# Six slots in place of five for the weight halves of the heads; the last expert's rows added by a one-hot product on TensorE

## What was changed

The ring of the heads has six slots; which half a split or a load waits for follows from that. The masks' landing and the gates' storing share a semaphore. The last expert's rows are not sent to the accumulator: a one-hot matrix (token number equal to the expert's token) is made by VectorE, TensorE multiplies it with the rows for each tile of 128 tokens, and VectorE adds the product to the tile as loaded. The load of the accumulator waits for the transfers of the fifteen other experts.

```diff
@@ -637,13 +637,17 @@
 
 
     TASKS = ["q0", "q1", "a0", "a1", "b0", "b1", "c", "v0", "v1", "vc", "g0", "g1"]
-    RING = 5
+    RING = 6
     HALF, QUARTER = P // 2, P // 4
     SMALL_TILES = range(1, 6)
 
     LAST_USE = ["q1", "c", "c", "vc", "g1"]
     FILL = [name for name in TASKS if name not in ("c", "vc")]
     assert len(FILL) == 2 * NFILL
+
+    def last_user(n):
+
+        return n - RING if n >= RING else max(m for m in range(HALVES) if m % RING == n)
 
     def fill_steps(name):
 
@@ -695,10 +699,9 @@
         ps_w = psum("w", [P, NC, P])
 
         s_raw = first["landed"] + [sem(f"w_landed{i}") for i in range(2, RING)]
-        s_mask = sem("masks_landed")
         s_out = sem("out_stored")
         s_zero = sem("constants_set")
-        s_fill = sem("gates_stored")
+        s_fill = sem("masks_landed_gates_stored")
 
         pe_z = Steps(ctx, nc, "h_pe_z", TASKS)
         act_z = Steps(ctx, nc, "h_act_z", TASKS)
@@ -726,7 +729,7 @@
         @block.sync
         def _(sp):
 
-            sp.dma_start(masks_wide, dram["masks"]).then_inc(s_mask, 16)
+            sp.dma_start(masks_wide, dram["masks"]).then_inc(s_fill, 16)
 
             def load_weights(g, lo=0):
                 for n in range(lo, HALVES):
@@ -736,8 +739,7 @@
                         at = sp.snap(BLOCKS[n // 2] + g * P)
                     k0 = (n % 2) * (KT // 2)
 
-                    before = n - RING
-                    sp.wait_ge(pool_w.sem, pool_w.after(g, f"tail{before}") if before >= 0 else pool_w.after(g - 1, f"tail{before + HALVES}"))
+                    sp.wait_ge(pool_w.sem, pool_w.after(g if n >= RING else g - 1, f"tail{last_user(n)}"))
                     sp.dma_start(w_raw[n % RING], w_in[:, k0:k0 + KT // 2, bass.ds(at, P)]).then_inc(s_raw[n % RING], 16)
 
             load_weights(0, 2)
@@ -755,11 +757,9 @@
 
             def split(g, n):
                 slot = n % RING
-                pool.wait_ge(s_raw[slot], 32 * g + 16 * (n // RING + 1))
-
-                before = n - RING
-                pool.wait_ge(pe_z.sem, pe_z.after(g, LAST_USE[before // 2]) if before >= 0
-                             else pe_z.after(g - 1, LAST_USE[(before + HALVES) // 2]))
+                pool.wait_ge(s_raw[slot], 16 * len(range(slot, HALVES, RING)) * g + 16 * (n // RING + 1))
+
+                pool.wait_ge(pe_z.sem, pe_z.after(g if n >= RING else g - 1, LAST_USE[last_user(n) // 2]))
                 pool.tensor_tensor(w_head[slot], w_raw[slot], zeros[:, 0:1].unsqueeze(2).broadcast_to([P, KT // 2, P]), ALU.add).then_inc(pool_w.sem, 1)
                 pool.wait_ge(pool_w.sem, pool_w.after(g, f"head{n}"))
                 pool.tensor_tensor(w_tail[slot], w_raw[slot], w_head[slot].bitcast(F32), ALU.subtract).then_inc(pool_w.sem, 1)
@@ -1054,7 +1054,7 @@
             head(NH - 1, None)
             store(NH - 1)
             act.wait_ge(s_out, 16 * (NH + 1))
-            act.wait_ge(s_fill, 16 * len(FILL))
+            act.wait_ge(s_fill, 16 * (1 + len(FILL)))
 
         @block.vector
         def _(v):
@@ -1062,7 +1062,7 @@
             v.sem_inc(v_r.sem, v_r.credit)
             v.sem_inc(v_p.sem, v_p.credit)
             v.wait_ge(s_zero, 3)
-            v.wait_ge(s_mask, 16)
+            v.wait_ge(s_fill, 16)
             v.tensor_copy(masks[:], masks_wide).then_inc(s_zero, 1)
             v.wait_ge(s_zero, 4)
 
@@ -1823,12 +1823,16 @@
         meansq = sb("meansq", [P, NT])
         neghalf = sb("neghalf", [P, NT])
         rstd = sb("rstd", [P, NT])
+        token_last = sb("token_last", [P, 1])
         gain, junk = w_raw[:, 0, 0, :], w_raw[:, 1, 0, :]
+        numbers, chosen = w_raw[:, 0, 1, :], w_raw[:, 1, 1, :]
         hx = [w_raw[:, 2 + i // 2, i % 2, :] for i in range(NT)]
         ps_g = psum("gate", [P, FF])
         ps_u = psum("up", [P, FF])
         ps_y = psum("down", [P, D])
         ps_t = psum("turn", [P, KT, P])
+
+        ps_sum = [ps_g, ps_u, ps_t[:].rearrange("p k t -> p (k t)")]
 
         s_gu = [sem(f"w_landed_{n}") for n in GU]
         s_d = [sem(f"w_landed_{n}") for n in DN]
@@ -1856,12 +1860,13 @@
         v_y = Steps(ctx, nc, "e_v_y", ["rows"])
         GROUPS = [(0, 1), (1, 2), (2, 4), (4, 6), (6, 8)]
         s_in = [sem(f"hx_landed{i}") for i in range(len(GROUPS))]
-        s_gain = sem("gain_landed")
+        s_gain = s_gu[GU.index("u2")]
         s_out = sem("out_stored")
         act_sq = sem("act_square")
         v_mean = sem("v_mean")
         v_out = sem("v_out")
         pool_rstd = sem("pool_rstd")
+        v_add = sem("v_chosen_and_rows_added")
 
         ident, gates, scale2, shift2 = keep["ident"], keep["gates"], keep["scale2"], keep["shift2"]
 
@@ -1932,8 +1937,9 @@
             iterations(sp, body)
             sp.wait_ge(v_gu.sem, v_gu.after(NE - 1, GU[-2]))
             sp.dma_start(gain, dram["final_g"].rearrange("(a d) -> a d", a=1).broadcast_to([P, D])).then_inc(s_gain, 16)
+            sp.dma_start(numbers, dram["numbers"].broadcast_to([P, T])).then_inc(s_gain, 16)
+            sp.wait_ge(s_add, 16 * (NE - 1))
             sp.wait_ge(v_d.sem, v_d.after(NE - 1, DN[-1]))
-            sp.wait_ge(s_add, 16 * NE)
             for (lo, hi), landed in zip(GROUPS, s_in):
                 src = dram["acc"][lo * P:hi * P, :].rearrange("(t p) d -> p t d", p=P)
                 dst = hx[lo].unsqueeze(1) if hi - lo == 1 else w_raw[:, 2 + lo // 2, :, :]
@@ -1978,7 +1984,7 @@
             def body(e):
                 if known(e + 1, 1, NE):
                     gather(e + 1)
-                if known(e - 2, 0, NE):
+                if known(e - 2, 0, NE - 1):
                     scatter(e - 2)
 
             gather(0)
@@ -2054,6 +2060,15 @@
                     turn_hidden(e)
 
             iterations(pe, body)
+            wait(pe, v_y, NE - 1, "rows")
+            pe.wait_ge(v_add, 1)
+            for i in range(NT):
+                if i >= len(ps_sum):
+                    pe.wait_ge(v_add, 1 + i - len(ps_sum) + 1)
+                for half in range(2):
+                    cols = slice(half * N512, (half + 1) * N512)
+                    last = pe.matmul(ps_sum[i % len(ps_sum)][:, cols], chosen[:, i * P:(i + 1) * P], rows[:, cols], start=True, stop=True)
+                last.then_inc(pe_top, 1)
 
         @block.scalar
         def _(act):
@@ -2110,9 +2125,8 @@
                         tokens(e + 1)
 
             iterations(act, body)
-            act.wait_ge(v_gu.sem, v_gu.after(NE - 1, GU[-1]))
             for i in range(NT):
-                act.wait_ge(s_in[[lo <= i < hi for lo, hi in GROUPS].index(True)], 16)
+                act.wait_ge(v_add, 1 + i + 1)
                 if i:
                     act.wait_ge(act_sq, i)
                 act.activation(junk, hx[i], ACT.Square, accum_out=sumsq[:, i:i + 1]).then_inc(act_sq, 1)
@@ -2148,7 +2162,8 @@
             v.wait_ge(pe_top, 1)
             v.tensor_copy(token[:], ps_g[:, 0:NE]).then_inc(v_top, 1)
             v.tensor_copy(weight[:], ps_g[:, NE:2 * NE]).then_inc(v_top, 1)
-            v.wait_ge(v_top, TOP_STEPS + 2)
+            v.tensor_copy(token_last[:], ps_g[:, NE - 1:NE]).then_inc(v_top, 1)
+            v.wait_ge(v_top, TOP_STEPS + 3)
 
             def split_gu(e, name):
                 n = GU.index(name)
@@ -2217,6 +2232,9 @@
                 for name in DN:
                     if d:
                         split_d(e - 1, name)
+                    if name == DN[-1] and isinstance(e, int) and e == NE:
+                        v.wait_ge(s_gain, 16 * NE + 32)
+                        v.tensor_scalar(chosen, numbers, token_last[:], None, ALU.is_equal).then_inc(v_add, 1)
                     if name == "d2":
                         if gu:
                             gated(e)
@@ -2234,12 +2252,18 @@
                 v.scalar_tensor_tensor(out=hx[i], in0=hx[i], scalar=rstd[:, i:i + 1], in1=gain,
                                        op0=ALU.mult, op1=ALU.mult).then_inc(v_out, 1)
 
-            v.wait_ge(s_gain, 16)
-            mean(0)
-            for i in range(NT):
-                if i + 1 < NT:
-                    mean(i + 1)
-                normed(i)
+            def add_rows(i):
+                v.wait_ge(pe_top, 1 + i + 1)
+                v.wait_ge(s_in[[lo <= i < hi for lo, hi in GROUPS].index(True)], 16)
+                v.tensor_tensor(hx[i], ps_sum[i % len(ps_sum)][:], hx[i], ALU.add).then_inc(v_add, 1)
+
+            for i in range(NT + 2):
+                if i < NT:
+                    add_rows(i)
+                if 1 <= i <= NT:
+                    mean(i - 1)
+                if i >= 2:
+                    normed(i - 2)
 
 
 _IN = ["x", "c", "ctx", "c_ctx", "lb_logits", "w_mod", "b_mod", "norm1_g", "w_in", "hgrn_norm_g", "w_a", "w_pool",
@@ -2295,7 +2319,7 @@
             pos = np.arange(n)
             return np.clip(pos + w // 2 - 1, 0, n - 1) + 1 - np.clip(pos - w // 2, 0, n - 1)
         icount.append((1.0 / (span(ROWS)[:, None] * span(GRID_W)[None, :])).reshape(-1))
```

(2 more changed lines are left out.)

## The program it belongs to

```python
zx = ux @ w_in                        # columns: q, i, ff, fb, og (8 heads of 128), pooling, gates
...
ox_f, _ = chunked_recurrence(qx, kxf, ix, gxf, sc_f)
ox_b, _ = chunked_recurrence(flip(qx), flip(kxb), flip(ix), flip(gxb), sc_b)
...
vals, idx = lax.top_k(jnp.swapaxes(probs, 1, 2), cap)      # 16 experts x 128 tokens
xg = u[bidx, idx]
hid = silu(einsum('becd,edf->becf', xg, w_e_gate)) * einsum('becd,edf->becf', xg, w_e_up)
y = einsum('becf,efd->becd', hid, w_e_down) * vals[..., None]
new_hx = new_hx + g2x * zeros_like(u).at[bidx, idx].add(y)
...
return rms_norm(hx, final_g)
```

## Where the time went without the edit

| what | value |
|---|---|
| time, median of 3 runs | 1983.57 us (1982.84 to 1985.09) |
| the profiled execution | 1982.09 us, span 1980.3 us |
| mean granted TensorE clock | 0.96 |
| TensorE matmul, busy | 1778.1 us (90%) |
| VectorE, busy | 1316.8 us (66%) |
| ScalarE, busy | 757.0 us (38%) |
| GpSimd, busy | 658.1 us (33%) |
| a plain f32 product, 128x128 by 128x512 (b_ps_y, 16 of them) | 0.59 us each |

### Profiler output for the unedited kernel

The page is one execution under the profiler, slowest core; times in us unless marked ns, Lnnn a source line. Parts: engine busy times, 40 slices in busy tenths (PEclk is TensorE's granted clock), DMA queues, the critical chain, the costliest instruction groups (busy, mean ns, idle before and its releaser), DMA issues. The chain is left out here.

```text
span 1980.3 us, 30531 instructions
## 1 busy us (share of the span) xinstructions
PE 1778.1 (90%) x11747; PEld 1471.0 (74%) x11747; DVE 1316.8 (66%) x1413; ACT 757.0 (38%) x917; POOL 658.1 (33%) x390
## 2 busy tenths in 40 slices
PE   5999999999999999999969979934899999999992
PEld 3788777878788887878757768823788787887872
DVE  5770036465564747474637984584899999999984
ACT  5110112223231323223230005441777777777662
POOL 2353432434251515335324310023043332433423
PEclk8999999999999999999989999966999999999996
DMA  9222310101010101011148753252999999999995
GB/s 319 92 96 95 106 42 23 44 23 50 26 42 21 48 16 48 23 41 48 44 168 278 229 203 116 96 199 75 381 376 381 391 373 392 388 377 391 374 343 191
DMA packets 173007, 345.02 MB, mean 174 GB/s; under 512 B 9143, under 2 KB 99996, under 8 KB 172830
## 3 DMA queue, kind: packets, MB, share of 16 engines
q1 hardware_dynamic: 143780, 285.52, 39.3%
q10 hardware_dynamic: 24570, 42.06, 5.9%
q0 software_dynamic: 4608, 16.78, 3.3%
HBM read 308.68 MB, written 35.65 MB: 174 GB/s over the span
## 5 line engine op out<-in xcount | busy, mean ns | idle before, releaser
L2160 DVE TENSOR_TENSOR e_w_tail<-e_w_raw,e_w_head 128x2048 fp32r<-128x2048 f32 x122 | 272.4, 2282 | 8.3 <-ACT e_w_head L2067 8.3
L2067 ACT ACTIVATE e_w_head<-e_w_raw 128x2048 fp32r<-128x2048 f32 x128 | 236.3, 1904 | 16.1 <-DMA e_w_raw<-in_w_e_gate 8.9
L86 PE MATMUL h_ps_z<-ux_head,h_w_head 128*128 128x512 f32 (+1 forms) x560 | 209.5, 374 | 0.0
L88 PE MATMUL h_ps_z<-ux_head,h_w_tail 128*128 128x512 f32 (+1 forms) x560 | 204.8, 366 | 0.0
L87 PE MATMUL h_ps_z<-ux_tail,h_w_head 128*128 128x512 f32 (+1 forms) x560 | 204.6, 365 | 0.0
L1974 POOL TENSOR_TENSOR e_settled<-e_zero_u 128x1 uint32<-128x1 uint32 x16 | 124.1, 7756 | 233.5 <-DVE e_rows L2199 233.5
L86 PE MATMUL h_ps_z<-ux_head,first_head 128*128 128x512 f32 (+1 forms) x352 | 135.3, 384 | 19.4 <-POOL h_w_tail L765 14.5
L2165 DVE TENSOR_TENSOR e_w_tail<-e_w_raw,e_w_head 128x2048 fp32r<-128x2048 f32 x64 | 143.5, 2284 | 8.1 <-ACT e_w_head L2073 8.1
L763 POOL TENSOR_TENSOR h_w_head<-h_w_raw,h_zeros 128x512 fp32r<-128x512 f32 x54 | 58.6, 1085 | 238.7 <-PE h_ps_z L88 235.3
L88 PE MATMUL h_ps_z<-ux_head,first_tail 128*128 128x512 f32 (+1 forms) x352 | 131.2, 373 | 0.0
L87 PE MATMUL h_ps_z<-ux_tail,first_head 128*128 128x512 f32 (+1 forms) x352 | 131.0, 372 | 0.0
(11 more groups left out here) (307 smaller groups left out, 4348.9 us busy)
## 6 DMA issues: line engine op xcount, KB each, us to landing
e_w_raw<-in_w_e_gate SPq DMA_DIRECT2D x64, 1024.0 KB, 9.9
e_w_raw<-in_w_e_up SPq DMA_DIRECT2D x64, 1024.0 KB, 7.3
e_w_raw<-in_w_e_down SPq DMA_DIRECT2D x64, 1024.0 KB, 7.1
stage<-in_w_mod ACTq DMA_DIRECT2D x16, 1024.0 KB, 5.4
h_w_raw<-in_w_in SPq DMA_DIRECT2D x54, 256.0 KB, 2.9
first_raw<-in_w_in SPq DMA_DIRECT2D x36, 256.0 KB, 2.9
wmod<-in_w_mod SPq DMA_DIRECT2D x8, 1024.0 KB, 10.2
m_gate<-scr_gates SPq DMA_DIRECT2D x16, 512.0 KB, 4.4
```

The source lines that it names most:

```text
L86: pe.matmul(out, w[0], x[0], start=start, stop=False)
L88: return pe.matmul(out, w[1], x[0], start=False, stop=stop)
L2067: act.activation(w_head[:, n % SPLIT], w_raw[:, n % RAW], ACT.Copy).then_inc(act_gu.sem, 1)
L2160: v.tensor_tensor(w_tail[:, n % SPLIT], w_raw[:, n % RAW], w_head[:, n % SPLIT].bitcast(F32), ALU.subtract).then_inc(v_gu.sem, 1)
```

## On the chip

Faster: a run takes 0.98% less time than it did.

The changed kernel took 1965.69 us (median of 4 runs, 1964.22 to 1966.97), the kernel before 1984.33 us (median of 4). The ratio is 0.9902, with a 95% interval of 0.9885 to 0.9920: 18.6 us less. The span of the profiled execution fell from 1980.3 to 1963.5 us, the mean granted clock stood at 0.964.

The account below looks back on a forecast made before the run. TensorE was taken to set the pace in the heads, VectorE at the end. Gains 14.5 - 1.5 + 5.2 = 18.2 us gave 1965.4 us, range 1961.0 to 1970.5.

Parts of the forecast that it names:

- The stop before the values projection: Heads, between context projection and first values: TensorE's wait for half 7's split, 1.6 us in each of seven heads, goes.
- The stop in the first projection: First projection of the heads stage: TensorE's wait of 3.0 us for GpSimd goes with six slots.
- What comes back in the heads: Heads, early levels: VectorE passes slowed beside GpSimd take back 1.5 us in all.
- the earlier split of half 5: Heads: half 5, no longer waiting for q1, falls among early levels; a VectorE pass there takes 2.31 us, not about 1.2.
- The end: After the last expert's rows: accumulator load starts some 12.6 us earlier, VectorE then sets the end; 5.2 us gained.
- VectorE's two passes a tile: End of the kernel: an addition and a scaling of 1.25 us each, 2.55 us with the mean, set the end.
- the load's last piece: End of the kernel: takes about 15 us, is there by 1957.5 and no longer sets the end.
- the last scaling: End of the kernel: VectorE's final scaling ends near 1970.2, where it had ended at 1975.4, 5.2 us earlier.
- 14.5: Heads stage: the waits that go, 11.5 us in the seven heads plus 3.0 in the first projection.
- The outcome that would have made the kernel slower: Heads: moved split stretches four VectorE passes by 1.1 us in seven heads, 31 us, TensorE waiting throughout: 1995 us; slower 0.01.

## Looking back

### Why the prediction was right, and where its terms were off

**The main cause of the 18.6 us.** Two separate things, which add up: by the two ratios below to 16.7 us, inside the interval of the whole change (about 16 to 23 us). With five slots, TensorE stopped in every head because the weights that it needed for the values could be split into their slot only after the projection before had read that slot; the sixth slot takes that stop away. The slots alone gave a ratio of 0.9947, 10.5 us. With the six slots kept and that single dependency put back, nothing was left: ratio 0.9999 (0.9984 to 1.0014), and a wait of 11.5 us in seven heads as before the change. At the end, the load of the accumulator no longer waits for the last expert's adding transfer; this alone gave 0.9969, 6.1 us, and the stretch from the last rows to the end fell from 32.1 to 26.0 us.

**The stop before the values projection, put at 1.6 us a head: the mechanism right, the size too small.** The forecast took TensorE's idle time, 1.64 us. What counts is the distance from the start of the transposes of the keys to the first product of the values: 531.07 to 533.75 before (2.68 us), 528.86 to 529.65 after (0.79). In this head the stop cost 1.89 us. The weight loads' wait for the same release had shown it in the kernel before:

```profile
PEld h_ps_z L86 <- POOL h_w_tail L765: 13.2, 7, 1.9
```

The stop in the first projection, put at 3.0 us, went as well: from the first product of the heads to the first root the changed kernel took 3.4 us less.

**What comes back in the heads, put at 1.5 us in all: too small, and put down to the wrong half.** The period of a head fell by 1.47 us, not 1.89, so 0.4 us a head came back, 2.9 in seven; in the waits of one period, that for the masked scores rose from 1.0 to 1.5 us. The forecast named the earlier split of half 5. Two more kernels put the halves back one at a time. With five slots, where half 5 waits for the projection q1 and half 7 for the context projection, the period is 90.11 us. With six slots and half 7 alone held at its old place it is 89.92, and the waits for the masked scores stay at their old size (6.1 us in seven heads, against 6.3): the early split of half 5 cost nothing there. With half 5 alone held it is 88.67, with neither 88.64: nothing again. So the cost is that of half 7, which moved from behind the context projection to the levels of the recurrence, where VectorE is busy. Put back, it brought the stop of 1.89 us again, but only 1.28 us of period, so in its new place it costs 0.6 us a head; the rest of the six slots' order gives 0.2 back.

The means are passes that GpSimd and VectorE make at the same time. With half 5 held, a VectorE addition ran in 1.22 us in place of 2.32, and another, a level later, in 2.33 in place of 1.22; with half 7 held, one of 1.26 us took 0.41. The Trainium skill says, in "SBUF — State Buffer", section "Who interferes with whom", that a VectorE instruction with two SBUF inputs contends with a GpSimd instruction that reads SBUF; these three pairs of passes agree. Which of the stretched passes TensorE waited for was not measured.

**The last head, not in the forecast: 1.7 us back.** It took 85.98 us in place of 84.25. TensorE waits 2.7 us there for the state, in both kernels; in the changed one the granted clock of the output products that follow was 0.50 (1.2 GHz) for 3.4 us, from 988.0 to 991.4, where it stayed at 1.00 (2.4 GHz) before. From one pair to the next it took 0.43 us in place of 0.22:

```profile
987.78 0.44 PE L901 MATMUL h_ps_o<-h_v_tok,h_scores 128*128 128x128 f32 x2
988.02 0.64 PE L902 MATMUL h_ps_o<-h_state,h_q 128*128 128x128 f32 x2
988.45 0.63 PE L903 MATMUL h_ps_o<-h_state,h_q 128*128 128x128 f32 x2
```

The same stretch of 6 us, before and after: busy time and count of TensorE, its weight loads, VectorE, ScalarE and GpSimd; the last numbers are the granted clock, the DMA share and GB/s:

```profile
995.00:1001.00 6.00, 3.99 (x35) 3.99 (x36) 1.78 (x6) 0.00 (x0) 0.00 (x0) 1.00 0.00 0
```

```profile
985.00:991.00 6.00, 3.99 (x22) 3.99 (x23) 1.78 (x6) 0.00 (x0) 0.00 (x0) 0.75 0.00 0
```

3.4 us at half speed are the 1.7 us. This is not simply the price of a sixth slot: of seven traces, both with five slots and one of five with six slots (half 5 held back) are without it. What decides it stays open.

**The end, put at 5.2 us: 6.2 measured, with errors against each other and one saving left out.** The forecast had the load begin when the transfer before the last had landed (it did), end before it was needed (it did), and VectorE's two passes a tile set the pace (they do, without a gap from the third tile to the eighth). Its 15 us for the load's last piece are those of the whole load (1954.84 to 1969.90); the last piece took 13.2. The first addition was put 1.1 us after the rows; it came 2.08 us after them. A plain f32 product of 128x512 was costed at 0.59 us, the duration of one record, but the trace of the kernel before has 16 such records for 8 products: two records make one product. The two products of a tile take 1.82 us from tile to tile at first (1937.58 to 1939.40), 0.9 each, and TensorE so sets the pace of the first two additions, 3.4 us in place of 2.5. The Trainium skill, "FP8 and Floating Point Precision", section "TensorE Precision Notes", has a true f32 product pass the array four times; the 0.86 us of such a product in a row, against 0.23 from one fp32r product of 128x512 to the next here, 3.8 times, agree with that.

Against this, a round of VectorE took 2.39 us, not 2.55, as passes overlap at their ends: 1.0 us less in six. The forecast's sum leaves 3.1 us for what it calls the last scaling; two scalings are left there, with a wait for the root, and they took 3.0. So the last scaling was put 22.0 us after the rows and came 22.8 us after them, and by it the gain was 4.4 us (before, it came 27.2 us after the rows).

The other 1.8 us came from the stores, which the forecast left as they were. Before, a store took 4.7 us to land (median) and the span ended 4.9 us after the last scaling; now it is 2.6 us and 3.1. The views by stretch (start and end, us, VectorE busy, granted clock, share of the DMA engines, GB/s), before and after, show what changed:

```profile
1970.00:1975.00 5.00, 4.23 (x6) 0.50 1.01 415
```

```profile
1948.00:1953.00 5.00, 5.00 (x7) 1.00 0.53 211
```

Before, the load and the stores together, and then the stores alone, kept the DMA engines full up to the last store; now a store comes every 2.4 us and they stand half idle between. That this is the reason for the 1.8 us is argued from these shares.

With the adding transfer gone but the load held until the last rows were done, the stretch from the rows to the end was 28.6 us: 3.5 of the 6.2 us come without the early load (the 1.8 of the stores among them, as its stores too land in 2.6 us), and 2.7 with it.

**The total.** Forecast 18.2 us less, measured 18.6. That the two are so near is luck in part. In the traces the heads gave 10.6 us, where the forecast had 14.5 - 1.5 = 13.0, and the end 6.2, where it had 5.2: 16.8 together. The stop was larger than put, but the give-back in the heads was larger too and a slower clock took 1.7 us; the end was better by a saving that had not been seen. The outcome that would have made the kernel slower, stretched VectorE passes that TensorE waits for, was real in kind, but cost 0.4 us a head where that outcome had four passes of 1.1.

### What to carry to other kernels

In a ring, look not at whether it runs dry but at which consumer's release each refill waits for: one slot more pays when it moves a refill from a consumer just ahead of the need to an earlier one, and the trace names it as a short stop that returns once a period. Ask then where the refill's work goes, since work moved from a quiet stretch of VectorE into a busy one gives back part of the gain. When a last transfer and a load follow each other at the end of a kernel, merging the last piece on chip lets the load start early, but what then sets the pace here is the engine that merges, and the stores behind it.

### What the runs showed of the hardware that was not expected

- A plain f32 product of 128x512 stands in the trace as two records of 0.59 us and takes about 0.86 us in a row of them (four records, two products, in 1.72 us from 1939.40 to 1941.12 in the changed kernel).
- The wait before a product is best read from start to start: the idle time of TensorE said 1.64 us where the start came 1.89 us earlier without the stop.
- Beside GpSimd passes of 128x512, a VectorE addition of 128x1024 took 2.32 us in place of 1.22, and one of 128x256 took 1.26 in place of 0.41. Where GpSimd's passes ran decided what TensorE paid: nothing for half 5, 0.6 us a head for half 7.
- Around a wait of 2.7 us in the last head, TensorE's granted clock went down from 2.4 to 1.2 GHz for 3.4 us in four traces of seven and stayed up in three, with the same instructions around it.
